# Rows moved between stages, the sample attention's copies moved to ScalarE, and late routing reordered, in a hybrid decoder step

### What does this kernel compute?

```python
v1, i1 = lax.top_k(s1, 16); v2, i2 = lax.top_k(s2, 16)      # per token and head, 8 heads
cand = v1[..., :, None] + v2[..., None, :]
best, sel = lax.top_k(cand.reshape(t, 8, 256), 16)          # "routing": 128 experts a token
gate = softmax(best)
act  = gelu(einsum('tkd,td->tk', peer_u[eid], xt))
out  = einsum('tk,tkd->td', gate * act, peer_v[eid])
```

### Which lines change?

1. Stage 4: the copies that DVE made behind the softmax are ACT's, in the same order (the last one as two instructions), and one semaphore takes the place of two. DVE goes from L1070 to its rows and from there to the next pair's rows, with no wait for PE until the next pair's scores.
2. Rows: `stage4(22, 8)` for `stage4(14, 6)` (120 rows for 80), `stage5` 10 a chunk for 14 (80 for 112), `stage6` 6 for 7 (48 for 56). The count at the end of stage 6 is 338 as before.
3. Stage 9, block 2's routing: 8 rows ahead of the first head, then 4 a head (2 behind the last) for 5 a head.
4. Block 2's build: of its 32 batches (k = 32 to 63) the odd ones have the second key's one-hot made by DVE in one instruction (`is_equal`, 128x512), the even ones by ACT as before. DVE routes only heads 0 and 1 of block 3 there; heads 2 to 7 and both halves of the samples are routed beside `products(0)`, between 7 groups of 16 rows.
5. The second build has a row in three batches of four (48 rows; 51 and one behind before). `Xn[0]` and `Xn[1]` change roles for block 3 and the samples; the block's gain is loaded earlier by SP, the samples' at chunk 56 behind a wait for all of block 3's routing. ACT copies a block's three lists in one instruction instead of three. PE waits for one of two copies of the first half's sums before the second build, and for the other before `products(1)`.

```diff
@@ stage4, scalar
                         act.wait_ge(s_wS, 3 * pr + 1)
                         act.activation(wTs[:, 0:8, :].rearrange("p j c -> p (j c)"), PS[:, 5, :], ACT.Copy).then_inc(s_wA, 1)
+                        act.wait_ge(s_wS, 3 * pr + 2)
+                        act.activation(wTs[:, 8:16, :].rearrange("p j c -> p (j c)"), PS[:, 6, :], ACT.Copy).then_inc(s_wA, 1)
+                        act.wait_ge(s_wS, 3 * pr + 3)
+                        act.activation(wTs[0:NS, 16, :], PS[0:NS, 7, 0:64], ACT.Copy).then_inc(s_wA, 1)
+                        act.wait_ge(s_v, 4 * (pr + 1))
+                        act.activation(vo[0:64], PS[0:64, 4, :], ACT.Copy).then_inc(s_vo, 1)
+                        act.wait_ge(s_vt, pr + 1)
...
+                        for bb in range(2):
+                            ins = act.activation(attT[1][:, :, cols][:, :, NT * bb:NT * (bb + 1)],
...
+                        ins.then_inc(s_pve, 1)
@@ stage4, vector
                                         ALU.mult).then_inc(s_c64, 1)
-                        v.wait_ge(s_wS, 3 * pr + 2)
-                        v.tensor_copy(wTs[:, 8:16, :].rearrange("p j c -> p (j c)"), PS[:, 6, :]).then_inc(s_wB, 1)
...
                         use_some(v, values_cols)
-                        v.wait_ge(s_v, 4 * (pr + 1))
-                        v.tensor_copy(vo[0:64], PS[0:64, 4, :]).then_inc(s_vo, 1)
-                        v.wait_ge(s_vt, pr + 1)
...
@@ stage9, sync
-                    sp_.dma_start(Xn[0][0:NS], io["norm2_g"][0].partition_broadcast(NS)).then_inc(s_g2s, 16)
-                    sp_.wait_ge(s_route, 2 * PH)
-                    sp_.dma_start(Xn[1], io["norm2_g"][0].partition_broadcast(P)).then_inc(s_g2b, 16)
+                    sp_.dma_start(Xn[0], io["norm2_g"][0].partition_broadcast(P)).then_inc(s_g2b, 16)
                     for n in range(3, NK):
                         sp_.wait_ge(s_chunk, n - 2)
                         chunk(n)
+                        if n == NH1 - 8:
+                            sp_.wait_ge(s_route, 2 * PH)
+                            sp_.dma_start(Xn[1][0:NS], io["norm2_g"][0].partition_broadcast(NS)).then_inc(s_g2s, 16)
@@ stage9, scalar
                     def build(half, blocks):
                         todo = batches(half, blocks)
-                        differences(*todo[0])
-                        for n, (k, t) in enumerate(todo):
-                            one_hot(k)
-                            if n + 1 < len(todo):
-                                differences(*todo[n + 1])
+                        mine = [batch for batch in todo if by_scalar(batch[0])]
+                        differences(*mine[0])
+                        for k, t in todo:
+                            if by_scalar(k):
+                                one_hot(k)
+                                after = mine[mine.index((k, t)) + 1:]
+                                if after:
+                                    differences(*after[0])
                             keep(k, t)
@@ stage9, vector
                     def coefficients(half, k, t):
                         if k >= 2:
                             v.wait_ge(s_spread, k - 1)
+                        if not by_scalar(k):
+                            did(v.tensor_tensor(hot2[:, k % 2], iota.unsqueeze(1).broadcast_to([P, 4, NK]),
+                                                lists[:, 1, t:t + 4].unsqueeze(2).broadcast_to([P, 4, NK]), ALU.is_equal))
...
+                    use_some(v, 8)
                     for head in range(PH):
...
-                        use_rows(v, min(used[0] + 5, end_of(1, 0)))
+                        use_rows(v, min(used[0] + 4, end_of(1, 0)))
...
+                    for k, t in batches(0, [1]):
+                        coefficients(0, k, t)
+                        if k == 36:
+                            pairs3(0)
+                        if k == 41:
+                            experts3(0)
+                        if k == 46:
+                            keys3(1)
+                        if k == 51:
+                            pairs3(1)
+                        if k == 56:
+                            experts3(1)
...
+                    for head in range(PH - 1):
+                        use_some(v, 16)
+                        if head + 2 < PH:
+                            keys3(head + 2)
+                            pairs3(head + 2)
+                            experts3(head + 2)
...
                     for k, t in batches(1, [0, 1]):
                         coefficients(1, k, t)
-                        if k % 5 < 4:
+                        if k % 4 < 3:
                             use_some(v, 1)
@@ build_trunk
-                stage4(14, 6)
-            stage5(g, 14 if g else 0)
-            stage6(g, 7 if g else 0)
+                stage4(22, 8)
+            stage5(g, 10 if g else 0)
+            stage6(g, 6 if g else 0)
```

More of the change, by code:

```diff
@@ L971, in turn_keys @@
                         if n < 3 and pr:
[L972 to L973 removed]
+                            pe.wait_ge(s_wA, 3 * pr)
                         elif U >= 3:
@@ L1474, in build_trunk @@
         iota = const[:, C_IOTA:C_IOTA + NK]
-        fgb = Xn[0]
+        fgb = Xn[1]
         junk2 = at(W_AT, D)
@@ L1514, in batches, with by_scalar, by_scalar_upto @@
                 return [(first + k, 128 * blocks[0] + 4 * k) for k in range(32 * len(blocks))]
+            def by_scalar(k):
+                return not 32 <= k < 64 or k % 2 == 0
+            def by_scalar_upto(k):
+                return sum(by_scalar(b) for b in range(k + 1))
             def scores_at(c, i):
@@ L1589, in by_slot @@
                         act.wait_ge(s_cutT, b + 1)
-                        for a, scale in ((0, 1.0), (1, -1.0), (2, 1.0)):
-                            ins = act.activation(lists[:, a, P * b:P * (b + 1)], PS[:, 4, a * P:(a + 1) * P],
-                                                 ACT.Copy, scale=scale)
-                        ins.then_inc(s_lists, 1)
+                        act.activation(lists[:, :, P * b:P * (b + 1)], PS[:, 4, 0:3 * P].rearrange("p (a t) -> p a t", a=3),
+                                       ACT.Copy).then_inc(s_lists, 1)
                         act.wait_ge(s_lists, b + 1)
@@ L1723, in _ @@
                     products(0)
+                    pe.wait_ge(s_summed, 1)
+                    build(1, [0, 1])
                     pe.wait_ge(s_summed, 2)
-                    build(1, [0, 1])
                     products(1)
@@ L1868, in _, with keys3, pairs3 @@
                     cut_list(1)
-                    todo = batches(0, [1])
-                    for head in range(PH):
-                        v.wait_ge(s_score3, PH)
+                    v.wait_ge(s_score3, PH)
+                    def keys3(head):
                         top_keys(score3[:, head], False)
                         settle()
-                        if head == 0:
-                            v.wait_ge(s_lists, 2)
-                        coefficients(0, *todo[4 * head])
+                    def pairs3(head):
@@ new lines, in _ @@
+                    v.wait_ge(s_g2b, 16)
+                    did(v.scalar_tensor_tensor(Xn[0], h1[:, 1, :], rstd[:, 3:4], Xn[0], ALU.mult, ALU.mult))
+                    settle()
+                    for head in range(PH - 1):
[4 more added lines that the diff above has]
+                            experts3(head + 2)
+                        if head >= PH - 3:
+                            r = head - (PH - 3)
+                            if r < 2:
+                                top_keys(scoreS[r], False)
+                                settle()
+                                logits_done(best_pairs(gate1[:, 256 + 16 * r:256 + 16 * r + 16]), r == 1)
+                                experts(eid1[:, 256 + 16 * r:256 + 16 * r + 16])
```

51 lines of the change are left out of this document (20 added, 31 removed).

### What does the profiler show before the change?

One profiled execution on the slowest core, in us unless ns is written; L12 is line 12 of the kernel. 1 busy time (PEld: TensorE's weight loads), 2 busy tenths in 40 slices (PEclk: granted clock), 3 DMA queues, 4 the chain that ended last, 5 costly groups with the idle time before them and its releaser, 6 DMA issues. The chain is left out here.

```text
span 4378.6 us, 33328 instructions
## 1 busy us (share of the span) xinstructions
PE 3406.5 (78%) x12703; PEld 2282.7 (52%) x12703; DVE 2639.7 (60%) x3869; ACT 681.8 (16%) x1709; POOL 1472.4 (34%) x868
## 2 busy tenths in 40 slices
PE   7979998969758888878888694112799996799990
PEld 6868887846543333556666573111544445544440
DVE  2350001849975443656547669999956648866668
ACT  2430000002222221000000101222500007500010
POOL 0000000015524444454436434886122212322236
PEclk9989999989888888989999896555599995599995
DMA  5334444459957788799989877998299987799999
GB/s 166 123 106 154 154 146 134 153 185 379 379 184 305 325 340 345 274 359 359 360 322 394 319 286 288 408 413 350 86 422 421 423 365 259 282 424 423 424 422 377
DMA packets 367905, 1317.42 MB, mean 301 GB/s; under 512 B 19541, under 2 KB 237302, under 8 KB 238594
## 3 DMA queue, kind: packets, MB, share of 16 engines
q0 software_dynamic: 124416, 939.58, 52.8%
q1 hardware_dynamic: 242542, 375.35, 24.2%
q10 hardware_dynamic: 788, 0.36, 0.0%
HBM read 1308.38 MB, written 6.83 MB: 300 GB/s over the span
## 5 line engine op out<-in xcount | busy, mean ns | idle before, releaser
L231 POOL DMA_INDIRECT area<-in_peer_u_dram,area x544 | 940.1, 1728 | 2148.0 <-DVE area L242 1094.1
L242 DVE CUSTOM_DVE_ANT_0 area<-area 128x2048 f32<-128x2048 f32 x544 | 1229.0, 2288 | 239.3 <-DMA area<-in_peer_u_dram,area 237.9
L1708 PE MATMUL PS<-area 128*128 128x512 f32 x2048 | 879.3, 592 | 0.0
L248 DVE SCALAR_TENSOR_TENSOR area<-area 128x2048 f32<-128x2048 f32 x288 | 677.0, 2351 | 198.0 <-DMA area<-in_peer_v_dram,area 172.7
L231 POOL DMA_INDIRECT area<-in_peer_v_dram,area x288 | 486.7, 1690 | 664.2 <-DVE area L248 555.0
L1708 PEld LDWEIGHTS PS<-area 128*128 128x128 f32 x2048 | 389.1, 190 | 489.8 <-issue 489.8
L1694 PE MATMUL PS<-area 128*128 128x64 f32 x1024 | 251.2, 427 | 371.0 <-issue 234.9
L1133 PE MATMUL PS<-area 128*128 128x256 f32 (+1 forms) x2048 | 483.4, 399 | 37.5 <-DMA area<-in_w_in_dram 32.4
L1133 PEld LDWEIGHTS PS<-area 128*128 128x128 f32 x2048 | 395.5, 193 | 123.6 <-DMA area<-in_w_in_dram 34.2
L1694 PEld LDWEIGHTS PS<-area 128*128 128x128 f32 x1024 | 228.1, 328 | 395.2 <-issue 263.8
L1218 PE MATMUL PS<-area 128*128 128x256 f32 (+1 forms) x1280 | 283.4, 384 | 32.4 <-DMA area<-in_w_out_dram 29.0
(11 more groups left out here) (295 smaller groups left out, 2671.0 us busy)
## 6 DMA issues: line engine op xcount, KB each, us to landing
area<-in_peer_v_dram SPq DMA_DIRECT2D x128, 1024.0 KB, 9.1
area<-in_w_in_dram SPq DMA_DIRECT2D x56, 2048.0 KB, 8.2
area<-in_w_out_dram SPq DMA_DIRECT2D x16, 2048.0 KB, 8.7
area<-in_peer_wq_dram SPq DMA_DIRECT2D x16, 2048.0 KB, 8.9
area<-in_w_att_up_dram SPq DMA_DIRECT2D x16, 1024.0 KB, 5.9
area<-in_w_lru_up_dram SPq DMA_DIRECT2D x16, 1024.0 KB, 8.9
area<-in_peer_u_dram,area POOLq DMA_INDIRECT x544, 10.3
area<-in_x_prompt_dram SPq DMA_DIRECT2D x8, 1024.0 KB, 7.2
```

The lines of the kernel that those rows point to most:

```text
L231: g_.indirect_dma_start(ring[SLOT[c]], None, io[("peer_u", "peer_v")[table]][0], bass.IndirectOffsetOnAxis(ap=slot_col(eid0, eid1, tb, j), ...
L242: v.tensor_tensor_reduce(row, row, Xn[(0, 1, 0, 1, 0)[tb]], 1.0, 0.0, ALU.mult, ALU.add, act).then_inc(s_used, 1)
L248: v.scalar_tensor_tensor(dst, row, act, dst, ALU.mult, ALU.add).then_inc(s_used, 1)
L1708: ins = pe.matmul(PS[:, 4 * b + q, :], spread[i // 32][:, i % 32, P * b:P * (b + 1)], vrows[n % 3][:, 512 * q:512 * (q + 1)], start=False, ...
```

### How long did it take before?

| | us |
|---|---|
| median of 3 runs | 4379.29 (4375.94 to 4385.23) |
| profiled execution, its own time | 4380.42 |
| span of its trace, first to last instruction | 4378.6 |
| PE busy, share of the span | 3406.5, 78% |
| DVE busy | 2639.7, 60% |
| GpSimd busy | 1472.4, 34% |
| ACT busy | 681.8, 16% |
| moved by DMA | 1317.42 MB, mean 301 GB/s |

### What happened to the run time?

Faster: a run takes 3.0% less time than it did.

The changed kernel takes 4246.50 us (median of 4 runs, 4246.32 to 4248.97) against 4379.77 us before (4375.94 to 4385.23): ratio 0.9696, 95% interval 0.9679 to 0.9713. The forecast was 4270 with a range of 4220 to 4330, so the side and the range were right and 24 us were missed. The span of the profiled execution fell from 4378.6 to 4244.5 us.

| stretch, from the first matmul of its stage | before | after | change | forecast |
|---|---|---|---|---|
| up to stage 5's first L1133 (stages 1 to 3 and 4) | 1802.0 | 1803.1 | +1.1 | +22 |
| stage 5, to the first L1218 | 479.6 | 391.7 | -87.9 | -85 |
| stage 6, to L1289 | 213.6 | 196.8 | -16.8 | -13 |
| stage 7 | 30.0 | 29.6 | -0.4 | 0 |
| block 2's routing, to the first turn of the lists (now L1694) | 200.1 | 192.7 | -7.3 | -14 |

What follows compares the result with a forecast made beforehand. Stage 5's rows delay weights, stage 4 has idle DMA, DVE and ACT bind block 2's routing and build. 22 - 85 - 13 - 14 - 19 = -109 us against 4380.4 gives 4271, median 4270; range 4220 to 4330.

Steps and rivals of the forecast that it cites:

- Stage 5: 10 rows a chunk leave DMA room for weights; all PE stalls but one of 14.1 us go: -85 us.
- Stage 6: Eight rows less; the longest weight stall shortens by 3 us, the others by 10: -13 us.
- Stage 4: 40 more rows make the stage bound by DMA, the copies cost nothing by themselves: +22 us.
- 120 us a pair: Stage 4: 46 units, 117 us of DMA, plus 3 us idle; +4 us for each of three pairs.
- Rival (b): Stage 4: GpSimd's first issue stays shut out, 11.60 us, each pair: 36 us more, 4306; chance 0.15.
- Rival (e): Stage 4: DVE's row bursts shut GpSimd out, a pair takes 149 us: 4436 us; chance 0.04.
- Block 2's routing: 8 rows fill DVE's wait ahead of the first head, 19.5 us, less 6 for late weights: -14 us.
- ends some 6 us late: Block 2's routing: loading the third head's weights, 2 MB behind 8 rows, ends 6 us late.
- Block 2's build: One-hots divided between ACT and DVE: two batches in 4.83 us for 6.24, less 3 us lateness: -19 us.
- rival (d): Block 2's build: ACT's wait for PE eats all gain from dividing one-hots: 19 us more, 4289; chance 0.06.
- Beside products(0): 112 rows and 8 heads' routing on DVE fit within the 449 us PE takes: change 0.
- the 15 us in hand: Beside products(0): DVE's last wait was to be some 15 us long.

Runs made afterwards that it cites:

- the two runs that divide the change: Kernel before with only the new row counts, 4329.48 us; changed kernel with only the row counts set back, 4300.70 us.
- the run with the copies alone: Changed kernel with the rows dealt out as before (14 and 6, 14, 7), ACT keeping the copies: 4300.70 us, ratio 0.9820.
- the run with the 32-partition copy: Changed kernel with the 32-partition copy of the turned weights put back on DVE directly ahead of stage 4's 8 rows: 4288.51 us, ratio 0.9782.
- that with the 128-partition one: Changed kernel with the 128-partition copy of the turned weights put back on DVE directly ahead of stage 4's 8 rows: 4249.74 us, ratio 0.9698.
- the run with both copies: Changed kernel with both copies of the turned weights back on DVE, the 32-partition one first: 4285.97 us, ratio 0.9785.
- the run on ACT alone: Changed kernel with all one-hots of block 2's build on ACT, routing left in its new places: 4269.15 us, ratio 0.9755.

### Why was the prediction right, and where it was off?

The 24 us that were missed are mostly stage 4's: it came out 21 us below its forecast, stages 5 and 6 and block 1's build 10 together, and block 2's routing 7 above.

**Stage 5, right (-85, measured -87.9).** One stall of 15.0 us stayed, where one of 14.1 had been allowed, and the slow restarts went with the others. It lies in the second chunk, as had been said; the first chunk's rows began 20 us behind its first matmul. That the rows and nothing else do it is shown by the two runs that divide the change: 390.6 us with 10 rows a chunk, 481.0 with 14, whatever stage 4 does.

**Stage 6, right (-13, measured -16.8).** Of 29.0 us of stalls one of 15.2 remained.

**Stage 4, mis-sized (+22, measured +1.1).** The mechanism was the forecast's: the stage is bound by DMA and GpSimd's long issues are gone. The term that failed is "120 us a pair". It priced a unit at 2.55 us from the windows that run at 412 GB/s and added 3 us of idle DMA. A pair with 46 units took 114.2 us, which is 2.48 us each; the windows of the three pairs show 424 GB/s, and none of 5 us has a DMA share under 0.95. Three pairs came out 5.4 us shorter than before instead of 12 longer; the first pair cost 12.5 for 16, the end gave 6.1 for 4: 1.1 in all. The working also never asked how long the old pair would be without its long issue: 100 us, as the run with the copies alone shows, and that is what the rows were really added to.

**Rival (b), priced right.** 4 x 9 = 36 us for the issues that stay: the run with the 32-partition copy stands 39 us above that with the 128-partition one (31 of them in stage 4 by the profiles), the run with both copies 36 (37 in stage 4). The reason given against it (the copies ahead of the rows go) was the right one, and one copy of 0.2 us decided it. Of the two that it names only that on 32 partitions stands ahead of those rows; the one on 64 stands behind the values. **Rival (e)** does not come up: without such a copy GpSimd issues once a row beside DVE's bursts, 1.91 + 0.30 = 2.21 us.

**Block 2's routing, half (-14, measured -7.3).** The step that failed is "ends some 6 us late": it was 9.72, and with the slow matmuls behind it DVE lost 10.7 us at the second head. PE's first two heads also took 1.2 us longer. 19.5 - 10.7 - 1.2 = 7.6.

**Block 2's build, right (-19, measured -19.5),** with 4.82 us for two batches where 4.83 had been worked out; rival (d) fell with the run on ACT alone, 102.7 us. **Beside products(0), right (0)**, but of the 15 us in hand only 3.5 were left. A row took 3.86 us for 3.79, 8 us in 112, and the last routing, 9 us, runs behind the last row, where no wait for a row covers it; the working had counted it as covered.

**Block 1's build** was costed at nothing and was 3.3 us shorter. It took between 323.4 and 327.3 us in the profiles whose code there is the same, so nothing is read into it.

### What carries over to other kernels?

When work is moved into a stage with idle DMA, find first what makes the DMA idle: here it was mainly one 0.2 us instruction a pair, worth 36 to 40 us with 30 rows a pair in three comparisons, and to a lesser part DVE's wait for the values. Judge a stage's new length by its own limit after the change (bytes over the best rate that such traffic reaches in this trace) and not by adding to the old length. And where two engines alternate on a job with two buffers, dividing every second item brings less than half, since the first engine then waits for the consumer; giving it all to the engine with time left was 8 us better in that stretch, with two heads' routing beside it.

### What did the runs show of the hardware that was not expected?

A DVE instruction on 32 partitions changes how the 128-partition rows behind it share with GpSimd. As long as DVE goes on from it without a gap, GpSimd's issue doesn't end until the burst of rows ends: 11.60 us is five rows of 2.21 and 0.55, 7.18 us is three and 0.55. After a gap, here of 0.04 us behind a wait for the copy's own semaphore, or where no such instruction stands ahead, it takes one row and 0.54: 2.75 us. In the kernel before, three copies on 32 partitions stand ahead of the first row with 0.03 us between, and the issue beside it took 2.74. It made no difference whether the copy read PSUM or SBUF, or whether a 128-partition copy followed it. The rows themselves show the state: 2.27 us and a read-out of 0.07 in such a burst, 2.28 or 2.29 and 0.08 otherwise, and the copy on 36 partitions in stage 2, ahead of four rows, gives the same 7.18 us in all profiles. The Trainium skill ("SBUF — State Buffer", section "Who interferes with whom") says that the lock between the two engines is held for a whole instruction; the trace agrees with it at one issue a row. In these bursts GpSimd stayed shut out over several instructions, so there the measurement decides. Why an instruction on part of the partitions does this stays open, and so does whether one on 64 would: the only one here, L1078 of the kernel before, has 2 us of idle DVE and a copy on 128 partitions behind it.
